# A decoder step on eight cores: head 0 copied raw, a cache page scored later, a projection moved behind the down stage

## The chip, the cores and the metric

The kernel runs on 8 cores of one Trainium2 chip. Each core has a TensorE for matmuls (PE; PEld in the profile is its loading of weights), a VectorE (DVE), a ScalarE (ACT), a GpSimd (POOL) and a SyncE (SP), which here issues the weight transfers. The engines run side by side, each works through its own list in order, and they meet at semaphores. Matmuls write to PSUM in eight banks; all else is in SBUF. The metric is the time of one execution in microseconds, that of the slowest core.

## The reference

One layer of a hybrid decoder is computed for 512 prompt tokens and 8 sample tokens, all in float32:

```python
z = rmsnorm(h, g_mix) @ w_in            # 2048 -> 5 x 1024 columns
q, k, v, u, vc = split(z)               # 8 heads or groups of 128 each
q, k = rmsnorm(q, g_q), rmsnorm(k, g_k) # per head
u, vc = gelu(u), layernorm(gelu(vc))    # per group
o_sb = stick_breaking(q, k, v)          # prompt: causal; sample: 1024 cached keys in 8 pages of 128
o_cm = u * (tril(w_s) @ vc + b_s)       # inside chunks of 128 tokens
h = h + concat(rmsnorm(o_sb), rmsnorm(o_cm)) @ w_out
f = rmsnorm(h)
h = h + (silu(f @ w_gate) * (f @ w_up)) @ w_down          # 5632 hidden columns
h = h + sigmoid(rmsnorm(h) @ w_ple_gate) * (p @ w_ple_proj)
```

Sigmoid attention of the stick-breaking kind needs no softmax: each key takes a share of what the later keys have left.

## The kernel before

**Tiles and stages.** Each core owns 64 prompt tokens and one sample token, 65 rows, and works through all the weights; keys and values are made for all 512 tokens on every core. The weights come as 206 units of 1.05 MB (128 rows by 2048 columns), in the order of the list `UNITS`, into the slots of a ring. SP issues each unit's load as soon as the slot's last reader has released it, and the order is fixed by `plan_ring`. Some slots are open only for a stretch of the list: two middle slots until the unit `MIDDLE_UNTIL`.

A matmul is done in three parts to keep float32 precision: ACT copies one half unit (a job) into a high part (`split_high`, L667), DVE subtracts it to get the low part (`split_low`, L930), and PE multiplies high by high, high by low, and low by high. The input x has been split in the same way. Small products (a first head's q and u, c, the projection of p) run plainly on float32, without a split.

The stages are these:
- head 0: k, q and u piece by piece as x comes in (`first_head`), with q and u in PSUM, features by tokens;
- heads 1 to 7: k in two jobs (`k_job`), sums of squares of the head before (`norm_sums`), its own q and u rows (`own_rows`), c of the head before (`c_tile`), its scores (`scores`), and q and u turned (`turn_rows`), 23 us a head;
- the value stage, eight steps j of two jobs, between which the chunk gating, the sample's eight pages of cached keys (gathered by POOL's DMA queue, multiplied and summed by DVE in `score_page`) and the attention weights are fitted in;
- attention times values, the output projection, the feed-forward stage in 11 chunks of gate and up, the down stage of 44 units, and 16 `ple` units for the last gate.

**Norm of x.** The rows of x are not normalised ahead of the matmuls; the root of their sum of squares `r_x` is multiplied in later. ACT squares x piece by piece (`square_x`), DVE adds the eight pieces (L970) and their two halves to `ssq` (L971), PE sums `ssq` over the partitions (`x_sums`, L1282 and L1298, in the middle of head 1's second k job), and ACT takes the roots (L671, L672). Head 0's q and u wait in PSUM for that: u is multiplied with `r_x` by `take_u` (L1002), q is squared, normed and written by `normalise`. `own_rows` of head 1 uses the same PSUM columns and so waits for both.

**Value stage.** Lists of what DVE does between the jobs of step j (`first`, `middle`, `last`) fix the order. Page 7 stands at the end of step 3, followed by the bias on the sample's scores (L1056). The gating (`gate_mixed`, L1113 to L1120) stands at the start of step 4, then the splits of v5. ACT squares the gated `o_cm` (L774) and PE sums it (`cm_sums`, L1282). `keep_sample` (L1063) closes step 4, and PE sums what it leaves (`sum_later_sample`, L1475 and L1477).

**Projection and end.** The two p units stand ahead of the gate units of chunks 7 and 9. `project(a)` (four times) runs behind a job named by `P_AT`, and ACT takes its result to SBUF (`take_proj`) six jobs later. Behind the last down job ACT splits the first `ple` job, copies four `down` banks (L886), PE turns them (L1669), POOL adds them to h, ACT and DVE split the result to `g_hi` and `g_lo` and take the squares of h (L903) for the last norm. The `ple` jobs come in pairs; behind the third pair (job 4) PE sums the squares.

Of the kernel before, what the change touches and what calls it, by code (L numbers as in the profile page):

```python
# [63 lines left out]
P_CHUNKS = (7, 9)  # L64
# [34 lines left out]
P_AT = {CHUNK_JOBS * n + 2 * half + 1: 2 * i + half for i, n in enumerate(P_CHUNKS) for half in range(2)}  # L99
TAKE_P = {job + 6: a for job, a in P_AT.items()}  # L100

# [35 lines left out]
MIDDLE_FROM, MIDDLE_UNTIL = ("v", 6), ("gate", 24)  # L137
# [66 lines left out]
def build(nc, w_units, x_t, x_own, p_t, cache_k, cache_v, page_table, g_mix, g_out, g_ffn, g_ple, g_q, g_k, ln_g,  # L204
          ln_b, w_s_t, b_s, sb_bias, w_s00, b_s0, key_mask, mix_mask, y_t, k_t, v_rows, v_s_t, chunk_v_t):
    with ExitStack() as ctx:
# [230 lines left out]
        def proj_ps(a):  # L437
            return banks[:, 5 + 2 * (a % 2), 0:4 * WIDE].rearrange("p (k n) -> p k n", n=WIDE)
# [54 lines left out]
        job_used, qu_taken = sem("job_used"), sem("qu_taken")  # L493
# [152 lines left out]
        def _(act):  # L646
# [50 lines left out]

            act.wait_ge(built, 1)
# [11 lines left out]
            def square_q(hd):  # L710
                act.wait_ge(u_ready, hd + 1)
                act.activation(q_sq[:, 0:MINE], q_ps, ACT.Square).then_inc(q_sq_done, 1)
# [78 lines left out]

            square_k(0)
            square_q(0)
            for hd in range(1, HEADS):
                split_high(job_of("q", hd, 0))
                if hd > 1:
                    square_q(hd - 1)
# [76 lines left out]
            for job in range(FFN_BEFORE, FFN_JOBS + PLE_AHEAD):  # L874
                split_high(JOBS + job)
                if job in TAKE_P:
                    take_proj(TAKE_P[job])
# [22 lines left out]
            split_high(PLE_FIRST + PLE_AHEAD + 2)  # L900
            for a in range(GROUPS):
# [15 lines left out]
        def _(dve):  # L917
# [47 lines left out]
            for i in range(1, X_PIECES):  # L965
                if i == 1:
                    split_low(2)
                    split_low(3)
                dve.wait_ge(x_sq_done, i + 1)
                chained(dve.tensor_tensor(x_piece(0), x_piece(0), x_piece(i), ALU.add))  # L970
            dve.tensor_tensor(ssq[:, :], x_piece(0)[:, 0, :], x_piece(0)[:, 1, :], ALU.add).then_inc(ssq_added, 1)  # L971

            dve.wait_ge(r_x_done, 1)
# [15 lines left out]
            def normalise(hd):  # L989
# [7 lines left out]
                dve.scalar_tensor_tensor(out=q[:, hd, :], in0=q_ps, scalar=gain_qs[:, 0:1], in1=norm[:, COLS:],  # L997
                                         op0=ALU.mult, op1=ALU.mult).then_inc(q_done, 1)

            def take_u(hd):  # L1000
                dve.wait_ge(q_sq_done, hd + 1)
                dve.tensor_tensor(u[:, hd, :], u_ps if hd else u_first_ps, r_x[:, own], ALU.mult).then_inc(u_done, 1)  # L1002
# [142 lines left out]
            for hd in range(1, HEADS):  # L1145
                if hd == 1:
                    take_u(0)
                split_low(job_of("q", hd, 0))
                if hd > 1:
                    take_z(hd - 2)  # L1150
                    take_u(hd - 1)
# [3 lines left out]
                if hd == 1:  # L1155
                    take_c(0)
# [3 lines left out]
                if hd > 1:  # L1160
                    take_c(hd - 1)
# [17 lines left out]
                     4: (gate_mixed,), 5: (normalise_cm, oc(0), exponents_sample), 6: (oc(2),),  # L1179
# [3 lines left out]
            last = {1: (page(0), page(1), page(2)), 2: (page(3), page(4)), 3: (page(5), page(6), page(7), bias_sample),  # L1183
# [91 lines left out]
        def _(pe):  # L1275
# [25 lines left out]
            def k_job(hd, part):  # L1301
# [58 lines left out]
            def own_rows(kind, hd):  # L1360

                cols = slice(0, P) if kind == "q" else slice(P, 2 * P)
                if kind == "q":
                    pe.wait_ge(q_done, hd)
                    pe.wait_ge(u_done, hd)
                for part in range(2):
# [55 lines left out]
            def c_tile(i):  # L1422
                pe.wait_ge(*((z_done, i) if i else (r_tok_done, 1)))
                if i == 0:
                    pe.wait_ge(u_done, 1)
# [95 lines left out]
            for hd in range(1, HEADS):  # L1521
                k_job(hd, 0)
                if hd == 1:
                    k_job(hd, 1)
                norm_sums(hd - 1)
# [4 lines left out]
                own_rows("q", hd)  # L1530
                if hd > 1:
# [265 lines left out]
```

## Time and profile before

| quantity | value |
|---|---|
| median of 3 timed runs | 857.95 us (854.87 to 858.41) |
| the profiled execution's own time | 860.38 us |
| its span, slowest core (core 1) | 858.6 us |
| spans of the cores 0 to 7 | 849.4, 858.6, 842.6, 855.0, 853.1, 849.6, 854.1, 847.6 us |
| PE busy | 813.7 us (95%) |
| DVE busy | 576.7 us (67%) |
| ACT busy | 460.5 us (54%) |
| POOL busy | 48.2 us (6%) |
| DMA | 231.86 MB, mean 270 GB/s |

A share of busy time is a mean over the whole span; stages differ. In a timeline a row holds the start, the length, the engine, the line of the kernel, the operation with what it writes and reads (`banks` is PSUM, `splits` holds high and low parts), and, in brackets, how long the engine was idle ahead of it and what released it. The granted clock is 1 at TensorE's 2.4 GHz level and 0.5 at its 1.2 GHz level.

### The profile page before, as it was taken

What the parts mean: (1) busy time and instruction counts of PE and PEld (TensorE: products, weight loads), DVE (VectorE), ACT (ScalarE), POOL (GpSimd) and SP (SyncE); (2) the same over time, 40 slices, a digit from 0 to 9 for tenths busy, and PEclk for the clock granted to TensorE, in tenths of its full rate; (3) what the DMA queues carried; (4) which work ended last, traced back from release to release, by engine and by line L of the source; (5) the groups of instructions that cost most, each with busy time, mean ns of one, the idle gap of its engine ahead of it and who ended that gap; (6) DMA issues with size and microseconds to landing.
All of it is one profiled execution on the core that took longest, in us unless ns stands there. A gap on an engine that the chain in (4) does not pass through costs nothing.

```text
span 858.6 us, 12448 instructions; the slowest of 8 cores (842.6 to 858.6 us)
## 1 busy us (share of the span) xinstructions
PE 813.7 (95%) x5160; PEld 631.2 (74%) x5160; DVE 576.7 (67%) x647; ACT 460.5 (54%) x532; POOL 48.2 (6%) x68
## 2 busy tenths in 40 slices
PE   4889999999999899999999999999997999999798
PEld 4889999998777788999555555565654555444697
DVE  3754334446589556225988998978778777777876
ACT  3734333333444110114877777767666666666784
POOL 4320000000013102000000000000000000000100
PEclk9989999999999999999999999999999999999899
DMA  8866555555234669988999999999999999999990
GB/s 249 236 216 201 198 198 177 175 192 200 99 123 150 215 230 312 341 278 283 313 336 338 338 343 332 340 337 331 344 339 339 331 339 341 330 343 342 336 307 29
DMA packets 36793, 231.86 MB, mean 270 GB/s; under 512 B 5824, under 2 KB 6592, under 8 KB 10496
## 3 DMA queue, kind: packets, MB, share of 16 engines
q1 hardware_dynamic: 33840, 222.11, 76.9%
q0 software_dynamic: 2752, 8.93, 3.4%
q8 instruction: 41, 0.67, 0.3%
q14 instruction: 16, 0.13, 0.1%
q10 hardware_dynamic: 144, 0.01, 0.0%
HBM read 229.97 MB, written 1.07 MB: 269 GB/s over the span
## 4 chain that ended last, share of the span: by engine, by line
PE 64%; DMA 22%; DVE 7%; ACT 3%; issue 2%; SPq 1%; POOL 0%; ACTq 0%; DVEq 0%
PE banks L1288 39%; DMA late_ring<-w_units 13%; DMA ring<-w_units 9%; PE banks L1314 9%; PE banks L1484 7%; PE banks L1322 3%; PE banks L1282 2%; DVE splits L930 2%; ACT splits L667 1%; DVE w_lo_late L930 1%; DVE x_raw L970 1%; PE banks L1559 1%; PE banks L1398 1%; DMA pages<-cache_k,rows 1%; DVE pages L1050 1%
## 5 line engine op out<-in xcount | busy, mean ns | idle before, releaser
L930 DVE TENSOR_TENSOR splits<-late_ring,splits 128x1024 fp32r<-128x1024 f32 x138 | 166.7, 1225 | 43.4 <-ACT splits L667 41.1
L930 DVE TENSOR_TENSOR splits<-ring,splits 128x1024 fp32r<-128x1024 f32 x104 | 125.5, 1222 | 87.7 <-ACT splits L667 86.6
L667 ACT ACTIVATE splits<-late_ring 128x1024 fp32r<-128x1024 f32 x138 | 143.1, 1056 | 71.2 <-PE banks L1288 43.8
L667 ACT ACTIVATE splits<-ring 128x1024 fp32r<-128x1024 f32 x104 | 108.2, 1055 | 136.0 <-PE banks L1288 75.6
L1288 PE MATMUL banks<-splits,f_hi 128*65 128x512 f32 x472 | 147.8, 394 | 0.0
L1288 PE MATMUL banks<-splits,x_hi 128*65 128x128 f32 (+1 forms) x704 | 125.2, 290 | 0.0
L1288 PEld LDWEIGHTS banks<-splits,x_hi 128*65 128x65 f32 (+1 forms) x704 | 89.4, 156 | 10.5 <-issue 0.5
L1288 PEld LDWEIGHTS banks<-splits,f_hi 128*65 128x65 f32 x472 | 63.3, 136 | 42.7
L1288 PE MATMUL banks<-splits,f_lo 128*65 128x512 f32 x236 | 92.8, 393 | 0.0
L1288 PE MATMUL banks<-splits,x_lo 128*65 128x128 f32 (+1 forms) x352 | 92.0, 286 | 0.0
L1288 PE MATMUL banks<-splits,hidden_hi 128*65 128x512 f32 x232 | 74.8, 404 | 9.6 <-DVE hidden L1222 5.9
L930 DVE TENSOR_TENSOR w_lo_late<-late_ring,w_hi_late 128x1024 fp32r<-128x1024 f32 x56 | 67.5, 1223 | 15.5 <-ACT w_hi_late L667 14.6
L1314 PE MATMUL banks<-x_hi,splits 128*128 128x258 f32 x448 | 77.5, 291 | 0.0
L667 ACT ACTIVATE w_hi_late<-late_ring 128x1024 fp32r<-128x1024 f32 x56 | 57.9, 1055 | 20.7 <-DMA late_ring<-w_units 12.7
L1314 PEld LDWEIGHTS banks<-x_hi,splits 128*128 128x128 f32 x448 | 64.7, 196 | 0.0
L1288 PEld LDWEIGHTS banks<-splits,x_lo 128*65 128x65 f32 (+1 forms) x352 | 54.8, 156 | 5.7
L1288 PEld LDWEIGHTS banks<-splits,hidden_hi 128*65 128x65 f32 x232 | 31.0, 138 | 36.3 <-DVE splits L930 16.1
L1288 PEld LDWEIGHTS banks<-splits,f_lo 128*65 128x65 f32 x236 | 32.0, 135 | 22.5
L930 DVE TENSOR_TENSOR w_lo_late<-ring,w_hi_late 128x1024 fp32r<-128x1024 f32 x36 | 43.2, 1221 | 6.6 <-ACT w_hi_late L667 6.3
L1288 PE MATMUL banks<-splits,hidden_lo 128*65 128x512 f32 x116 | 46.5, 401 | 0.0
L1314 PE MATMUL banks<-x_lo,splits 128*128 128x258 f32 x224 | 46.3, 289 | 0.0
L1288 PE MATMUL banks<-w_hi_late,f_hi 128*65 128x512 f32 x116 | 45.7, 394 | 0.0
(252 smaller groups left out, 1218.6 us busy)
## 6 DMA issues: line engine op xcount, KB each, us to landing
late_ring<-w_units SPq DMA_DIRECT2D x106, 1024.0 KB, 20.0
ring<-w_units SPq DMA_DIRECT2D x86, 1024.0 KB
middle_ring<-w_units SPq DMA_DIRECT2D x9, 1024.0 KB, 15.7
x_raw<-x_t SPq DMA_DIRECT2D x7, 516.0 KB, 11.3
brief_hi<-w_units SPq DMA_DIRECT2D x2, 1024.0 KB, 10.5
brief_lo<-w_units SPq DMA_DIRECT2D x2, 1024.0 KB, 11.9
ring<-w_units SPq DMA_DIRECT2D x2, 512.0 KB, 6.4
h<-x_own SPq DMA_DIRECT2D x1, 520.0 KB, 8.5
```

Of the source, the lines that this page charges most:

```text
L667: act.activation(w_high(job), src, ACT.Copy).then_inc(w_hi_done, 1)
L930: dve.tensor_tensor(w_low(job), src, w_high(job), ALU.subtract)\
L970: chained(dve.tensor_tensor(x_piece(0), x_piece(0), x_piece(i), ALU.add))
L1050: chained(dve.tensor_tensor(page, page, q_rows[:, :], ALU.mult))
L1282: return pe.matmul(dst, ones[:, :], src, start=first, stop=last)
L1288: mm = pe.matmul(acc, s, m, start=first and n == 0, stop=last and n == 2, **kw)
L1314: mm = pe.matmul(k_ps(hd)[:, a, :], w, x[:, k, a * HALF:(a + 1) * HALF], start=k == 0 and n == 0, stop=k == KT - 1 and n == 2)
L1322: mm = pe.matmul(acc, block_of(n, k), moving(k), start=k == 0, stop=k == KT - 1)
L1398: mm = pe.matmul(z_ps[:, c * OWN:(c + 1) * OWN], k_ring[:, hd % K_RING, c * P:(c + 1) * P], q[:, hd, 0:OWN], start=True, stop=True)
L1484: mm = pe.matmul(acc, block_of(n, t % 2 * HEADS + hd), wide(moving, hd), start=hd == 0, stop=hd == HEADS - 1)
L1559: mm = pe.matmul(av_ps[:, hd * OWN:(hd + 1) * OWN], v_tok[:, c, hd * P:(hd + 1) * P], z[:, c, hd, :], start=c == 0, stop=c == SLOT_CHUNKS - 1)
```

## The change

**Head 0.** DVE copies head 0's q and u out of PSUM as they are, right behind `first_head`, and counts that in a new semaphore `raw_taken`; u is multiplied with `r_x` in place later, q squared and normed from the copy. So `own_rows` of head 1 waits for the copies alone, and PE runs it ahead of head 0's `norm_sums` and `c_tile`. `x_sums` moves from the fourth block of head 1's second k job to its last. The unit u1 is loaded ahead of c0. DVE splits the two jobs of k1 behind the copies and fits the splits of q1 and u1 between the adds; ACT splits three of these four jobs ahead of the roots.

**Page 7** and the bias go from the end of step 3 to behind the gating in step 4.

**Projection.** The p units come behind the last down unit, `project` runs between and behind the turns of `down`, in the banks that the copies of `down` have emptied, and `take_proj` stands ahead of the squares of h. The two middle slots stay open until unit down 36 rather than gate 24.

```diff
-UNITS = [("k", 0), ("q", 0), ("u", 0), ("k", 1), ("q", 1), ("c", 0), ("u", 1), ("k", 2)]
+UNITS = [("k", 0), ("q", 0), ("u", 0), ("k", 1), ("q", 1), ("u", 1), ("c", 0), ("k", 2)]
...
-    if n in P_CHUNKS:
-        UNITS.append(("p", P_CHUNKS.index(n)))
...
-UNITS += [("down", i) for i in range(FT)]
+UNITS += [("down", i) for i in range(FT)] + [("p", i) for i in range(2)]
...
-MIDDLE_FROM, MIDDLE_UNTIL = ("v", 6), ("gate", 24)
+MIDDLE_FROM, MIDDLE_UNTIL = ("v", 6), ("down", FT - 8)
...
+            for job in range(job_of("q", 1, 0), job_of("q", 1, 0) + 3):
+                split_high(job)
             act.wait_ge(built, 1)
             act.wait_ge(x_sum_ready, 1)
...
             split_high(PLE_FIRST + PLE_AHEAD + 2)
+            for a in range(GROUPS):
+                take_proj(a)
...
+            add_squares(1)
+            dve.wait_ge(u_ready, 1)
+            dve.tensor_copy(q[:, 0, :], q_ps).then_inc(raw_taken, 1)
+            dve.tensor_copy(u[:, 0, :], u_first_ps).then_inc(raw_taken, 1)
+            split_low(2)
+            split_low(3)
+            for i in range(2, X_PIECES - 1):
+                add_squares(i)
+            split_low(job_of("q", 1, 0))
+            add_squares(X_PIECES - 1)
...
-                     4: (gate_mixed,), 5: (normalise_cm, oc(0), exponents_sample), 6: (oc(2),),
+                     4: (gate_mixed, page(7), bias_sample), 5: (normalise_cm, oc(0), exponents_sample), 6: (oc(2),),
...
-                    if (hd, part, b) == (1, 1, 3):
+                    if (hd, part, b) == (1, 1, 7):
                         x_sums()
...
                 if hd == 1:
                     k_job(hd, 1)
+                    own_rows("q", hd)
+                    own_rows("u", hd)
                 norm_sums(hd - 1)
...
             def project(a):
...
-                if a >= 2:
-                    pe.wait_ge(proj_done, a - 1)
+                pe.wait_ge(*((down_done, a + 2) if a < GROUPS - 1 else (final_done, 1)))
...
                 mm.then_inc(down_turned, 1)
+                if a % 2:
+                    project(a // 2)
+            project(2)
+            project(3)
```

On DVE, behind the last low parts of x (`x_lo`) and the sample's column (`xs`), stood before (`splits` here are the two jobs of k1, `x_raw` the squares):

```order
L958 SCALAR_TENSOR_TENSOR x_lo<-x_last,gain_mix,x_hi 128x516 x2
L963 COPY xs<-x_mine 128x16
L930 TENSOR_TENSOR splits<-ring,splits 128x1024 x2
L970 TENSOR_TENSOR x_raw<-x_raw 128x1032 x6
L970 TENSOR_TENSOR x_raw<-x_raw,x_last 128x1032
L971 TENSOR_TENSOR ssq<-x_raw 128x516
L974 TENSOR_SCALAR e_x<-banks 128x516
L977 TENSOR_SCALAR gain_qs<-gain_q 128x1
```

and stands now (the second group of `splits` is q1's first job, the last two are q1's second and u1's first):

```order
L963 SCALAR_TENSOR_TENSOR x_lo<-x_last,gain_mix,x_hi 128x516 x2
L968 COPY xs<-x_mine 128x16
L972 TENSOR_TENSOR x_raw<-x_raw 128x1032
L976 COPY q<-banks 128x65
L977 COPY u<-banks 128x65
L935 TENSOR_TENSOR splits<-ring,splits 128x1024 x2
L972 TENSOR_TENSOR x_raw<-x_raw 128x1032 x5
L935 TENSOR_TENSOR splits<-ring,splits 128x1024
L972 TENSOR_TENSOR x_raw<-x_raw,x_last 128x1032
L985 TENSOR_TENSOR ssq<-x_raw 128x516
L935 TENSOR_TENSOR splits<-ring,splits 128x1024 x2
L990 TENSOR_SCALAR e_x<-banks 128x516
```

One add moved ahead of k1's splits, the two copies stand between, and the sum `ssq` has four more instructions ahead of it.

On DVE in the value stage, from the scoring of page 6 to the first split of v5, stood before (`pages` with `q_rows` is the product of a page, `z_s` its sum, `cm_tmp` and `o_cm` the gating):

```order
L1050 TENSOR_TENSOR pages<-pages,q_rows 128x1024
L1051 TENSOR_REDUCE z_s<-pages 128x8
L1050 TENSOR_TENSOR pages<-pages,q_rows 128x1024
L1051 TENSOR_REDUCE z_s<-pages 128x8
L1056 TENSOR_TENSOR z_s<-z_s,bias 128x64
L1113 TENSOR_TENSOR cm_tmp<-chunk_v,w 128x8
L1115 TENSOR_TENSOR cm_tmp<-banks,b_mix 128x8x64
L1117 TENSOR_TENSOR cm_tmp<-cm_tmp,b 128x8
L1120 TENSOR_TENSOR o_cm<-cm_tmp,u 128x520
L930 TENSOR_TENSOR splits<-ring,splits 128x1024
```

and stands now:

```order
L1066 TENSOR_TENSOR pages<-pages,q_rows 128x1024
L1067 TENSOR_REDUCE z_s<-pages 128x8
L1129 TENSOR_TENSOR cm_tmp<-chunk_v,w 128x8
L1131 TENSOR_TENSOR cm_tmp<-banks,b_mix 128x8x64
L1133 TENSOR_TENSOR cm_tmp<-cm_tmp,b 128x8
L1136 TENSOR_TENSOR o_cm<-cm_tmp,u 128x520
L1066 TENSOR_TENSOR pages<-pages,q_rows 128x1024
L1067 TENSOR_REDUCE z_s<-pages 128x8
L1072 TENSOR_TENSOR z_s<-z_s,bias 128x64
L935 TENSOR_TENSOR splits<-ring,splits 128x1024
```

The gating's four instructions no longer stand behind page 7 but ahead of it, and the bias and v5's split follow page 7.

On ACT behind the last down jobs stood before (the first `splits` is the first `ple` job, `f<-h` the squares of h):

```order
L667 ACTIVATE splits<-late_ring 128x1024
L886 ACTIVATE down<-banks 65x512 x4
L897 ACTIVATE g_hi<-y 128x260
L667 ACTIVATE splits<-late_ring 128x1024
L897 ACTIVATE g_hi<-y 128x260
L667 ACTIVATE splits<-late_ring 128x1024
L897 ACTIVATE g_hi<-y 128x260 x2
L667 ACTIVATE splits<-late_ring 128x1024
L903 ACTIVATE f<-h 128x260 x4
```

and stands now:

```order
L662 ACTIVATE splits<-late_ring 128x1024
L889 ACTIVATE down<-banks 65x512 x4
L900 ACTIVATE g_hi<-y 128x260
L662 ACTIVATE splits<-ring 128x1024
L900 ACTIVATE g_hi<-y 128x260
L662 ACTIVATE splits<-late_ring 128x1024
L900 ACTIVATE g_hi<-y 128x260 x2
L662 ACTIVATE splits<-ring 128x1024
L877 ACTIVATE proj<-banks 128x260 x4
L908 ACTIVATE f<-h 128x260 x4
```

The four copies of the projection, which stood in the feed-forward stage, are ahead of the squares; the split of the first `ple` job stays ahead of the copies of `down`.

## Rows read from the trace of the kernel before

**Rows 1.** Cores: span in us and mean granted TensorE clock.
```profile
core 1: 858.6 us, clock 0.983
...
core 6: 854.1 us, clock 0.983
```

**Rows 2.** Windows, core 1: us, busy PE PEld DVE ACT POOL, clock, DMA, GB/s.
```profile
410.00:796.00 386.00, 374.75 (x1665) 220.19 (x1664) 317.12 (x280) 276.81 (x284) 0.00 (x0) 0.99 1.00 336
```

**Rows 3.** Timeline, PE, core 1, early; start, us, operation, [idle].
```profile
35.65 0.48 PE L1314 MATMUL banks<-x_hi,splits 128*128 128x258 f32 x2
...
47.02 1.14 PE L1282 MATMUL banks<-ssq,ones 128*128 128x258 f32 x4 [3.16 <-DVE ssq L971]
...
68.07 0.48 PE L1314 MATMUL banks<-x_hi,splits 128*128 128x258 f32 x2
```

**Rows 4.** Windows, core 1, behind the wait of rows 3.
```profile
48.00:52.00 4.00, 4.00 (x22) 4.00 (x21) 1.41 (x4) 3.69 (x8) 0.43 (x1) 0.55 1.00 324
```

**Rows 5.** Timeline, PE, core 6, the same stretch.
```profile
37.47 0.48 PE L1314 MATMUL banks<-x_hi,splits 128*128 128x258 f32 x2
...
47.35 1.14 PE L1282 MATMUL banks<-ssq,ones 128*128 128x258 f32 x4 [1.68 <-DVE ssq L971]
...
65.08 0.49 PE L1314 MATMUL banks<-x_hi,splits 128*128 128x258 f32 x2
```

**Rows 6.** Timeline, PE and DVE, core 1, value stage around page 7.
```profile
276.25 1.89 PE L1457 MATMUL banks<-w_mix,vn_tok 128*128 128x64 f32 x16
...
286.46 2.96 PE L1282 MATMUL banks<-cm_tmp,ones 128*128 128x112 f32 x16 [2.79 <-ACT cm_tmp L774]
...
295.70 1.68 PE L1477 MATMUL banks<-soft_s,ones 128*128 128x56 f32 x14
...
281.38 1.23 DVE L1050 TENSOR_TENSOR pages<-pages,q_rows 128x1024 f32<-128x1024 f32 x1 [3.97 <-DMA pages<-cache_k,rows]
...
291.07 0.22 DVE L1063 SCALAR_TENSOR_TENSOR soft_s<-z_s,soft_s 128x64 f32<-128x64 f32 x1
```

**Rows 7.** Timeline, ACT and PE, core 1, behind the down stage.
```profile
796.17 1.06 ACT L667 ACTIVATE splits<-late_ring 128x1024 fp32r<-128x1024 f32 x1 [1.38 <-DMA late_ring<-w_units]
797.13 2.14 ACT L886 ACTIVATE down<-banks 65x512 f32<-65x512 f32 x4
...
803.70 1.33 ACT L903 ACTIVATE f<-h 128x260 f32<-128x260 f32 x4
...
798.00 1.79 PE L1669 MATMUL banks<-ident,down 65*128 65x65 f32 x16
...
811.84 0.34 PE L1288 MATMUL banks<-w_hi_late,g_hi 128*65 128x256 f32 x1 [1.81 <-DVE w_lo_late L930]
```

**Rows 8.** Timeline, DVE and ACT, core 1, squares and roots.
```profile
34.17 2.36 DVE L930 TENSOR_TENSOR splits<-ring,splits 128x1024 fp32r<-128x1024 f32 x2 [2.33 <-ACT splits L667]
36.45 7.57 DVE L970 TENSOR_TENSOR x_raw<-x_raw 128x1032 f32<-128x1032 f32 x6
44.05 2.18 DVE L970 TENSOR_TENSOR x_raw<-x_raw,x_last 128x1032 f32<-128x1032 f32 x1
...
50.73 0.23 DVE L1002 TENSOR_TENSOR u<-banks,r_x 128x65 f32<-128x65 f32 x1 [0.34 <-ACT q_sq L712]
...
48.25 0.69 ACT L671 ACTIVATE r_x<-banks,eps 128x516 f32<-128x516 f32 x1 [7.50 <-PE banks L1282]
```

**Rows 9.** Chain of waits, core 1; start, us, what: one head's q.
```profile
80.95 2.92 PE banks L1288 x48
```

**Rows 10.** Timeline, PE, core 7, value stage.
```profile
282.35 2.04 PE L1282 MATMUL banks<-cm_tmp,ones 128*128 128x112 f32 x16 [1.73 <-ACT cm_tmp L774]
...
290.00 1.68 PE L1477 MATMUL banks<-soft_s,ones 128*128 128x56 f32 x14
```

**Rows 11.** Timeline, PE, core 1, one of the four projections.
```profile
564.45 1.93 PE L1620 MATMUL banks<-p_in_t,late_ring 128*128 128x112 f32 x16
```

More of the change, by code:

```diff
@@ L98 @@
 UP_JOBS = CHUNK_JOBS * FFN_CHUNKS
-P_AT = {CHUNK_JOBS * n + 2 * half + 1: 2 * i + half for i, n in enumerate(P_CHUNKS) for half in range(2)}
-TAKE_P = {job + 6: a for job, a in P_AT.items()}
 def job_of(kind, i, part):
@@ L710, in square_q @@
             def square_q(hd):
-                act.wait_ge(u_ready, hd + 1)
-                act.activation(q_sq[:, 0:MINE], q_ps, ACT.Square).then_inc(q_sq_done, 1)
+                if hd:
+                    act.wait_ge(u_ready, hd + 1)
+                else:
+                    act.wait_ge(raw_taken, 2)
+                act.activation(q_sq[:, 0:MINE], q_ps if hd else q[:, 0, :], ACT.Square).then_inc(q_sq_done, 1)
             def rstd(hd):
@@ L790, in take_rows @@
                 act.activation(qu_rows[0:MINE, :], qu_tok_ps, ACT.Copy).then_inc(qu_taken, 1)
+            split_high(job_of("u", 1, 1))
             square_k(0)
             square_q(0)
-            for hd in range(1, HEADS):
+            take_rows(1)
+            rstd(0)
+            square_k(1)
+            split_high(job_of("k", 2, 0))
+            split_high(job_of("k", 2, 1))
+            for hd in range(2, HEADS):
                 split_high(job_of("q", hd, 0))
-                if hd > 1:
-                    square_q(hd - 1)
+                square_q(hd - 1)
                 split_high(job_of("q", hd, 1))
@@ L996, in normalise @@
                     .then_inc(k_done, 1)
-                dve.scalar_tensor_tensor(out=q[:, hd, :], in0=q_ps, scalar=gain_qs[:, 0:1], in1=norm[:, COLS:],
+                dve.scalar_tensor_tensor(out=q[:, hd, :], in0=q_ps if hd else q[:, 0, :], scalar=gain_qs[:, 0:1], in1=norm[:, COLS:],
                                          op0=ALU.mult, op1=ALU.mult).then_inc(q_done, 1)
@@ L1001, in take_u @@
                 dve.wait_ge(q_sq_done, hd + 1)
-                dve.tensor_tensor(u[:, hd, :], u_ps if hd else u_first_ps, r_x[:, own], ALU.mult).then_inc(u_done, 1)
+                dve.tensor_tensor(u[:, hd, :], u_ps if hd else u[:, 0, :], r_x[:, own], ALU.mult).then_inc(u_done, 1)
             def take_z(hd):
@@ L1182, in _ @@
                       6: (oc(3), value(2)), 7: (value(5), oc(5), value(6))}
-            last = {1: (page(0), page(1), page(2)), 2: (page(3), page(4)), 3: (page(5), page(6), page(7), bias_sample),
+            last = {1: (page(0), page(1), page(2)), 2: (page(3), page(4)), 3: (page(5), page(6)),
                     4: (keep_sample,), 5: (oc(1), value(1)), 6: (value(3),), 7: (value(7),)}
@@ L1362, in own_rows @@
                 cols = slice(0, P) if kind == "q" else slice(P, 2 * P)
-                if kind == "q":
+                if kind == "q" and hd > 1:
                     pe.wait_ge(q_done, hd)
                     pe.wait_ge(u_done, hd)
+                elif kind == "q":
+                    pe.wait_ge(raw_taken, 1)
                 for part in range(2):
@@ L1643, in _ @@
                     turn_hidden(n - 1)
-                if job in P_AT:
-                    project(P_AT[job])
             for job in range(UP_JOBS, FFN_JOBS):
@@ L1681, in _ @@
                 n, at = divmod(job, 8)
+                if n and at == 0:
+                    pe.wait_ge(proj_done, n)
                 acc = gate_ps(n)[:, at // 4 * 256:(at // 4 + 1) * 256]
```

40 lines of the change are left out of this document (20 added, 20 removed).

## Prediction

> **What bounds the kernel now.** I read the cores first [rows 1]: the run is as long as its slowest core, core 1 with 858.6 us, and core 6 stands for the others with 854.1. The whole execution took 860.38 us, so 1.78 lie around the span. It is 2.43 above the median of the timed runs (857.95); I make the sum against the execution and take 2.43 off at the end.
>
> Then the windows by stage [rows 2]. From 410 us to 796 us the DMA engines are busy 1.00 of the time and move 336 GB/s. TensorE (PE) is nearly full too, 374.75 of 386.00 us, but it has gaps and the DMA has none: the weights bound the feed-forward stages. So a microsecond saved ahead of 410 us arrives at the end, one saved on PE between 410 and 796 us does not, and behind 796 us PE and the chain around it count again.
>
> Last the chain of waits and the timelines at the three places of the change. At the start PE waits 3.16 us for the sum of squares `ssq` [rows 3] and then runs at the 1.2 GHz level: the granted clock is 0.55 in 48 to 52 us [rows 4]. Core 6 waits 1.68 us there and keeps its clock [rows 5]. In the value stage VectorE (DVE) waits 3.97 us for page 7 ahead of the gating, and PE waits 2.79 us for what comes of the gating [rows 6]. At the end ScalarE (ACT) waits for the first `ple` unit ahead of its copies of `down` [rows 7].
>
> **Part 1, head 0 raw.** Removed: PE's wait for `ssq` four blocks into k1's second half. It now comes four blocks later, and head 1's q and u stand ahead of head 0's norm.
> Added: DVE copies q and u out of PSUM behind the last matmul of head 0, and the split of k1's first half stands behind the copies. Before, that split was done by 34.17 + 1.2 = 35.4, ahead of PE, which began k1 at 35.65 [rows 3, 8]. Now it begins at about 35.75 + 0.15 (wake-up) and waits for two copies. No row shows a copy of 65 columns out of PSUM; the nearest is the product that reads the same columns, 0.23 us [rows 8]. The bounds are 0 (both copies hidden in the pipe) and 0.46; I take 0.35. With the split of 1.2 and the handover, PE starts k1 at 37.5: a new wait of 1.85 us, on every core, where there was none. The Trainium skill (VectorE: DVE Perf Modes, "The TRN2 errata") gives 120 cycles and one per column for a PSUM source, an estimate of 0.19 us a copy; by that the wait would be 0.1 us longer than with my 0.35, and no row here shows such a copy.
>
> The squares: seven adds of 1.26 us, one of them 2.18 [rows 8], which stood beside GpSimd's work. One is now made ahead of the copies; five, a split, one more and the sum follow the two splits. The sum with its handover took 47.02 - 44.05 - 2.18 = 0.8 [rows 3, 8]. 37.4 + 1.2 + 6.3 + 0.9 + 1.2 + 1.26 + 0.8 gives `ssq` at 49.05 on core 1 and 1.8 later, as its k1 starts [rows 5], on core 6. PE comes to the wait after 15 blocks of k1, where 11 took 47.02 - 3.16 - 35.65 = 8.2 us [rows 3]: 37.5 + 11.1 = 48.6. It waits 0.45 there; with the landing of q1's unit in doubt I take 0.6 on core 6 and 1.0 on core 1.
> Behind it, ACT has u1's first half, the roots, two squares and u1's second half in a row. Roots and squares took from 48.25 to just ahead of 50.73 [rows 8], some 2.3; with two ACT splits of 1.06 [rows 7] and DVE's of 1.2 the second half is ready 5.3 us behind the end of k1 at the latest, where PE needs it after q1 and half of u1, 1.5 x 2.92 = 4.4 us [rows 9]: a wait of 0.9.
> Sum of the new waits: 1.85 + 0.6 to 1.0 + 0.9 = 3.4 to 3.8.
>
> Before, the stretch from the start of k1 to that of k2 took 68.07 - 35.65 = 32.4 us on core 1 [rows 3] and 65.08 - 37.47 = 27.6 on core 6 [rows 5]. Core 6's, less its 1.68 of wait, is 25.9 us of work and small waits ahead of k2, which I leave as they are. So the stretch becomes 25.9 + 3.8 = 29.7 on core 1 and 25.9 + 3.4 = 29.3 on core 6: **core 1 gains 2.7, core 6 loses 1.7**. What a fall of the clock costs: core 1's 32.4 less 27.6 less the 1.5 by which it waited longer, 3.3 here, and 1.6 in the value stage (below). The new 1.85 lies next to core 6's 1.68, behind which the clock held, and below core 1's 3.16, behind which it fell; I give it one half, at 1.7.
>
> **Part 2, page 7 behind the gating.** Removed: the gating's wait for page 7's gather. The gating's last input, PE's mixing, is there at 276.25 + 1.89 = 278.1 on core 1 [rows 6], so its square is done by 281, and PE, which comes at 286.46 - 2.79 = 283.7, no longer waits: 2.79 us. Behind that wait the clock fell: from the column sums to the sample's sums took 295.70 - 286.46 = 9.2 us, on core 7, with a wait of 1.73 and no fall, 290.00 - 282.35 = 7.65 [rows 6, 10]. So **core 1 gains 2.8 + 1.6 = 4.4**, core 7 1.7, and I take 3.0 for core 6.
> Moved: page 7 (wait, product, sum, 2.5 us of work), the bias, and what is queued behind them on DVE: the splits of v5. They start right behind page 7, which lands when it did: 281.38 + 2.5 + 0.2 = 284.1, where the gating still came between. The sample's `keep`, which DVE began at 291.07, is then ready by 290, and PE asks for it 4.4 earlier than at 295.70, at about 291.3 [rows 6]. The cover is 1.3 us; gone, it costs what is missing.
>
> **Part 3, the projection behind the down stage.** Removed: four projections of 1.93 us of PE in the feed-forward stage [rows 11], and their four ACT copies. That stretch is bound by the weights: nothing gained. The two extra ring slots that the middle ring keeps until unit down 36 deepen a queue that is never empty: nothing.
> Moved: the two p units (2 x 1.05 MB) now load behind the last down unit, which so lands 2 x 1.05 MB / 336 GB/s = 6.2 us earlier. But the first `ple` unit has the same bytes ahead of it as before, and ACT splits it *before* it copies `down`: it waited there until 796.17 and copied from 797.13 [rows 7]. The copies therefore do not come earlier. PE, which went from the down stage to the turns at 798.00 without a wait, is through at about 792, waits 5.7 us, and finds its clock at half.
> The Trainium skill (TensorE: Matmul & The Clock Gate, "Architectural detail") calls ACT and DVE strict first-in first-out. By that the copies stay behind the split and the sum is the one below; an ACT that could pass its wait would give the time of the first rival. The trace agrees as far as it goes: the copies start within 1 us of that split's start [rows 7].
> Added behind the copies: PE's 1.8 us of turns and four projections of 1.8 to 1.93 end at 798.0 + 1.8 + 7.4 = 807.2 at full clock. ACT's copy of the last one comes before the squares of h, which started at 803.70 and now start at 807.5 [rows 7]. All that PE waits for at 811.84 hangs on these squares (table load, splits, DVE's sum): 3.8 us later. From there to the end PE is busy throughout, so it is paid in full. One fall on the turns and the first projections adds 1.7. I take **5.5 us lost**, between 3.8 (full clock) and 9 (a fall as core 1 had from 48 us on, 3.3 [rows 4], and another of 1.7 where PE waited 1.81 for job 4 and now waits longer [rows 7]).
>
> **Sum.** Core 1: 858.6 - 2.7 - 4.4 + 5.5 = 857.0. Core 6: 854.1 + 1.7 - 3.0 + 5.5 = 858.3. Several cores stand near core 6 and each has an even chance of a 1.7 us fall, so the slowest is at about 859.2. With 1.78 around the span and less the 2.43: **858.5 us**, no change that a measurement can tell. The gains and the loss are of one size.
>
> **Rivals.**
> 1. Faster: the p units give the down stage its 6.2 us after all, since the turns and projections run while the first `ple` unit still travels. For it: PE is free by 792 and the p units have landed. Against it: ACT's order. The tail would gain 2.4 (6.2 - 3.8) instead of losing 5.5: core 6 854.1 + 1.7 - 3.0 - 2.4 = 850.4, timed 849.8.
> 2. Slower: half clock in the tail. The place is PE behind the copies of `down`: 5.7 us of idle, then turns and all four projections at 1.2 GHz, a longer wait at job 4 and a second fall. For it: both waits of PE over 2.7 us in these rows [rows 3, 6] are followed by a fall. Against it: the fall in the value stage cost only 1.6. Price 9 in the tail and a fall at the start on core 6: 854.1 + 3.4 - 3.0 + 9 = 863.5, timed 862.9. It decides from a tail of about 9.5 us without a fall at the start, 8 with one.
> 3. The gating's stall only changes its name: page 7 now delays v5's splits or the sample's `keep`, and PE waits there. For it: 1.3 us of cover. Against it: nothing in this stretch has been later than page 7 itself. Without part 2's gain core 1 ends at 861.4 and core 6 at 861.3; timed about 861.5.
>
> **Chances.** Forecast 0.50, rival 1 0.15, rival 2 0.22, rival 3 0.13. A measurement of this kernel tells about 0.5% from no change, here 4.3 us: 853.7 to 862.2. All of rival 1 and 0.03 of the forecast lie below; 0.6 of rival 2, a third of rival 3 and 0.1 of the forecast's high end lie above: 0.18 faster, 0.54 same, 0.28 slower. The forecast's own range is 854 to 863; to hold 8 in 10 I reach to rivals 1 and 2: 850 to 866.
>
> **What would show it.** In the changed profile: a PE wait of about 1.9 us for DVE's split at the first matmul of k1, k2 starting near 65 on core 1 and near 67 on core 6. No wait of PE for the square of `o_cm`, and the sample's sums 4 us earlier against the start of the vn turns. ACT's first `ple` split waiting some 5 us for DMA while PE is idle, the copies of `down` right behind it, the squares of h at least 3.8 us further behind those copies than before, and PE's third pair of `ple` jobs 19 to 22 us behind the start of that split instead of 811.84 - 796.17 = 15.7 [rows 7]. The prediction is wrong if the copies of `down` start before the first `ple` unit lands, if k2 starts earlier on core 6 than now, or if the DMA share between 410 and 790 us falls below 0.97, for then the weights do not bound and the projection's removal counts.

## The result, and the profile after

The changed kernel took 878.89 us (median of 4 executions, 868.44 to 945.68) where the kernel before took 857.56 beside it: a ratio of 1.0175, interval 1.0146 to 1.0204. It is slower, and above the forecast's range. In three of the four executions, the profiled one among them, some cores had a mean granted clock between 0.81 and 0.95, as they have in some executions of the kernel before too, and the number can't be understood without that: the ratio leaves out the two longest of them, and the one execution without such cores took 868.44. Timed again on another chip, beside the kernel before, the ratio was 1.0088 (1.0070 to 1.0106), and I take that for the price of the change itself: 7.5 us of 851.9.

The cores view of the changed kernel (span in us, mean granted clock) shows both:

```profile
core 0: 872.7 us, clock 0.952
core 1: 872.9 us, clock 0.949
core 2: 859.7 us, clock 0.986
core 3: 857.3 us, clock 0.985
...
core 6: 864.6 us, clock 0.980
```

Cores 0 and 1 stand apart. The windows view of the same execution, core 1 and then core 3, from 50 to 200 us (us, busy time of PE, PEld, DVE, ACT, POOL, then clock, DMA share, GB/s):

```profile
50.00:200.00 150.00, 149.17 (x1377) 147.60 (x1376) 59.09 (x81) 52.59 (x71) 3.33 (x6) 0.81 0.59 168
...
50.00:200.00 150.00, 148.56 (x1534) 147.36 (x1535) 65.83 (x90) 58.38 (x78) 3.87 (x7) 1.00 0.58 183
```

Both cores are busy throughout, but core 1 gets 1377 matmuls done where core 3 gets 1534. So I read the change from core 3, and compare it with the cores of before.

**Head 1.** The timeline of PE, core 3, changed kernel (start, us, operation, idle before and its releaser), answers rows 3 and 5:

```profile
38.59 0.51 PE L1333 MATMUL banks<-x_hi,splits 128*128 128x258 f32 x2 [1.65 <-DVE splits L935]
...
50.17 1.14 PE L1301 MATMUL banks<-ssq,ones 128*128 128x258 f32 x4 [0.50 <-DVE ssq L985]
...
58.08 0.34 PE L1307 MATMUL banks<-splits,x_hi 128*65 128x128 f32 x2 [0.79 <-DVE splits L935]
...
65.98 0.51 PE L1333 MATMUL banks<-x_hi,splits 128*128 128x258 f32 x2
```

The three new waits are there: 1.65, 0.50 and 0.79 us, where 1.85, 0.6 and 0.9 were forecast. From the end of head 0 (38.59 - 1.65 = 36.94) to the start of k2 it is 29.0 us; the forecast had 29.3 [rows 5]. ACT's high parts of k1 and DVE's part of it, same core:

```profile
31.68 2.01 ACT L662 ACTIVATE splits<-ring 128x1024 fp32r<-128x1024 f32 x2 [0.50 <-DMA ring<-w_units]
...
37.05 0.23 DVE L976 COPY q<-banks 128x65 f32<-128x65 f32 x1 [4.54 <-PE banks L1361]
37.19 0.22 DVE L977 COPY u<-banks 128x65 f32<-128x65 f32 x1
37.32 3.44 DVE L935 TENSOR_TENSOR splits<-ring,splits 128x1024 fp32r<-128x1024 f32 x2
```

The two copies take 0.27 together, since they overlap; I had taken 0.35. The first split begins only behind them, although ACT had its high parts ready by 33.7: that is the 1.65.

**Page 7.** Engine by engine in the value stage, core 3, changed kernel (DVE, ACT, POOL, PE), answering rows 6:

```profile
278.94 1.23 DVE L1066 TENSOR_TENSOR pages<-pages,q_rows 128x1024 f32<-128x1024 f32 x1 [0.71 <-DMA pages<-cache_k,rows]
...
278.26 0.64 ACT L774 ACTIVATE cm_tmp<-o_cm 128x520 f32<-128x520 f32 x1 [0.81 <-DVE o_cm L1136]
...
281.69 1.94 POOL L590 DMA_INDIRECT pages<-cache_v,rows  x1 [2.65 <-DVE z_s L1067]
283.63 0.15 POOL L621 MEMSET cm_tmp<- 128x47 f32 x1
...
283.92 2.53 PE L1301 MATMUL banks<-cm_tmp,ones 128*128 128x112 f32 x16 [1.83 <-POOL cm_tmp L621]
```

The gating no longer waits: its square is done at 278.9, and PE comes to its column sums at 283.92 - 1.83 = 282.1. But PE waits those 1.83 us all the same, for another releaser. Its column sums read 112 columns, of which 47 are spare, and POOL clears those with a memset. The memset stands in POOL's list behind the gather of a value page, and that gather waits for page 7 to be scored. The kernel before had this too (POOL and ACT, core 1, beside rows 6):

```profile
284.13 0.94 POOL L595 DMA_INDIRECT pages<-cache_v,rows  x1 [3.55 <-DVE z_s L1051]
285.07 0.15 POOL L626 MEMSET cm_tmp<- 128x47 f32 x1
...
285.77 0.64 ACT L774 ACTIVATE cm_tmp<-o_cm 128x520 f32<-128x520 f32 x1 [6.75 <-issue]
```

There the memset ended at 285.2 and the square at 286.4, so rows 6 named the square alone.

**The end.** ACT and then PE, core 3, changed kernel, answering rows 7:

```profile
791.66 1.06 ACT L662 ACTIVATE splits<-late_ring 128x1024 fp32r<-128x1024 f32 x1 [7.06 <-DMA late_ring<-w_units]
792.62 2.02 ACT L889 ACTIVATE down<-banks 65x512 f32<-65x512 f32 x4
...
803.87 1.34 ACT L908 ACTIVATE f<-h 128x260 f32<-128x260 f32 x4
...
793.25 1.18 PE L1688 MATMUL banks<-ident,down 65*128 65x65 f32 x8 [5.28 <-ACT down L889]
794.22 3.43 PE L1641 MATMUL banks<-p_in_t,late_ring 128*128 128x112 f32 x16
...
797.98 1.99 PE L1641 MATMUL banks<-p_in_t,late_ring 128*128 128x112 f32 x16
...
811.97 0.33 PE L1307 MATMUL banks<-w_hi_late,g_hi 128*65 128x256 f32 x1 [2.78 <-DVE w_lo_late L935]
```

ACT waits 7.06 us for the first `ple` unit and copies `down` only behind its split; PE idles 5.28 us; the first projection takes 3.43 us where a later one took 1.99; the squares come 11.25 us behind the start of the copies (6.6 before) and the third `ple` pair 20.3 behind the split (15.7 before). The window from 410 to 790 us has a DMA share of 1.00 at 337 GB/s, as rows 2 had.

### The profile page after: what moved, and what is told of

It is laid out like the page before. It is cut to its first block, busy times and chain, and to the rows that moved or that the text cites. A ratio compares the mean times of both kernels' runs of the same rounds, so it can differ in the third digit from the quotient of the medians.

```text
span 872.9 us, 12456 instructions; the slowest of 8 cores (857.3 to 872.9 us)
## 1 busy us (share of the span) xinstructions
PE 827.8 (95%) x5160; PEld 645.4 (74%) x5160; DVE 577.1 (66%) x649; ACT 462.1 (53%) x532; POOL 50.4 (6%) x68
## 4 chain that ended last, share of the span: by engine, by line
PE 70%; DMA 23%; DVE 4%; ACT 2%; issue 1%; SPq 1%; POOL 0%; DVEq 0%; ACTq 0%
PE banks L1307 40%; DMA late_ring<-w_units 15%; PE banks L1333 10%; PE banks L1505 7%; DMA ring<-w_units 5%; PE banks L1341 4%; PE banks L1301 2%; DMA x_raw<-x_t 2%; DVE splits L935 1%; DMA pages<-cache_k,rows 1%; PE banks L1641 1%; ACT splits L662 1%; PE banks L1354 1%; PE banks L1419 1%; PE banks L1581 1%
## 5 line engine op out<-in xcount | busy, mean ns | idle before, releaser
L935 DVE TENSOR_TENSOR splits<-late_ring,splits 128x1024 fp32r<-128x1024 f32 x142 | 171.5, 1223 | 42.5 <-ACT splits L662 39.8
L662 ACT ACTIVATE splits<-late_ring 128x1024 fp32r<-128x1024 f32 x142 | 147.5, 1057 | 72.0 <-PE banks L1307 43.9
L662 ACT ACTIVATE splits<-ring 128x1024 fp32r<-128x1024 f32 x74 | 77.6, 1054 | 142.5 <-PE banks L1307 79.7
L935 DVE TENSOR_TENSOR splits<-ring,splits 128x1024 fp32r<-128x1024 f32 x74 | 91.1, 1242 | 78.0 <-ACT splits L662 77.6
L935 DVE TENSOR_TENSOR w_lo_late<-ring,w_hi_late 128x1024 fp32r<-128x1024 f32 x56 | 67.4, 1222 | 11.6 <-ACT w_hi_late L662 10.9
L1333 PEld LDWEIGHTS banks<-x_hi,splits 128*128 128x128 f32 x448 | 69.3, 214 | 1.8 <-DVE splits L935 1.8
L662 ACT ACTIVATE w_hi_late<-ring 128x1024 fp32r<-128x1024 f32 x56 | 58.4, 1057 | 19.2 <-DMA ring<-w_units 9.8
L935 DVE TENSOR_TENSOR splits<-middle_ring,splits 128x1024 fp32r<-128x1024 f32 x38 | 45.6, 1221 | 8.0 <-ACT splits L662 7.8
L935 DVE TENSOR_TENSOR w_lo_late<-late_ring,w_hi_late 128x1024 fp32r<-128x1024 f32 x36 | 43.4, 1223 | 9.1 <-ACT w_hi_late L662 8.5
L662 ACT ACTIVATE splits<-middle_ring 128x1024 fp32r<-128x1024 f32 x38 | 39.7, 1058 | 16.5 <-PE banks L1307 11.2
```

What stands on the lines that cost most here:

```text
L662: act.activation(w_high(job), src, ACT.Copy).then_inc(w_hi_done, 1)
L935: dve.tensor_tensor(w_low(job), src, w_high(job), ALU.subtract)\
L1333: mm = pe.matmul(k_ps(hd)[:, a, :], w, x[:, k, a * HALF:(a + 1) * HALF], start=k == 0 and n == 0, stop=k == KT - 1 and n == 2)
```

## The experiments

Ratios are to the kernel before, timed beside each kernel on the same chip; kernels in different rows were often on different chips. A cost "on the mean core" is the difference of the median of the eight cores' mean span, from the executions in which every core's mean clock was 0.97 or more.

| kernel | ratio | interval |
|---|---|---|
| part 1 alone, twice | 1.0062; 1.0054 | 1.0023 to 1.0101; 1.0027 to 1.0082 |
| part 2 alone, twice | 1.0024; 0.9992 | 0.9982 to 1.0066; 0.9982 to 1.0003 |
| part 3 alone | 1.0071 | 1.0033 to 1.0109 |
| POOL's memset early, alone | 1.0002 | 0.9988 to 1.0017 |
| part 2 and memset early, twice | 0.9969; 0.9963 | 0.9922 to 1.0015; 0.9948 to 0.9978 |
| part 1, splits of k1 first | 1.0015 | 1.0003 to 1.0028 |
| part 3, copies of down first | 1.0024 | 1.0009 to 1.0040 |
| the change with all three mends | 0.9977 | 0.9965 to 0.9988 |
| part 2, memset early, copies of down first | 1.0005 | 0.9993 to 1.0017 |

**The parts alone.** Each is the kernel before with the hunks of one part. Part 1, then part 2, then part 3:

> Part 1 of the change alone (head 0's q and u copied raw, head 1's q and u ahead of head 0's norm). Theory: PE waits 1.65 us for DVE's split at the start of k1 on every core, k2 starts 27.4 us behind that start, and so some 2 us later than before on the cores whose clock held before; the cores that had a fall gain 2 to 3. The slowest core is 0 to 3 us later: 857 to 861 us. Theory of the clock: the granted clock of 0.81 that a pair of cores showed from 44 to 203 us comes with this part, since PE then runs from k1 on without a pause on all cores; some executions will show a pair with a mean clock of 0.95 and a span 15 us longer. Rival: the pair's clock has nothing to do with part 1, and no execution here shows it.

> Part 2 alone (page 7 and the bias behind the gating). Theory: no gain, because PE's column sums also wait for a POOL memset of spare columns (cm_tmp, 47 columns) that stands in POOL's list behind the gather of a value page, and that gather waits for page 7 to be scored. PE's wait ahead of the column sums stays at 1.7 to 3 us, its releaser becomes POOL's memset, and the time is 856 to 859. Rival (the prediction's): the wait of PE is gone, the sample's sums come 2 to 4 us earlier on every core and the time is 853 to 856.

> Part 3 alone (p units behind the last down unit, projection behind the down stage). Theory: the copies of down wait behind the split of the first ple job, 7 us for DMA; the turns and projections take 10 us instead of 1.8, the squares of h start 11.3 to 12 us behind the copies instead of 6.9, the third pair of ple jobs 19.5 to 20 us behind them instead of 14.9; every core ends 5 us later: 862 to 864 us. Rival: the weights stage gives back some of its 6.2 us, and the time is 857 to 859.

By the ratios part 1 costs 4.6 to 5.3 us, part 2 nothing that can be told, part 3 6.1. But three of the executions that count for part 1 had two cores at a mean clock near 0.95. On the mean core part 1 costs 3.5 and then 3.4 us (its three waits come to 2.9), part 3 5.0, and the whole, on a chip of its own, 7.4. The parts so add up to some 8.5; the 1 us between is less than these few executions can tell. Part 3's rival, that the weights stage gives something back, fell; so did the half of part 1's theory that ties the clock of 0.81 to it, since the kernel before had cores with a mean clock below 0.97 in 19 of 30 executions on that chip as well.

**Two waits on page 7.** The memset goes ahead of the value pages:

```diff
+            pool.wait_ge(vn_done, HEADS + 1)
+            pool.memset(cm_tmp_wide[:, HEADS * MINE:], 0.0).then_inc(spare_cleared, 1)
             for pg in (2, 3, 0, 1):
                 load_v_page(pg)
-            pool.wait_ge(vn_done, HEADS + 1)
-            pool.memset(cm_tmp_wide[:, HEADS * MINE:], 0.0).then_inc(spare_cleared, 1)
```

With part 2, without it, and part 2 alone again:

> Part 2, and POOL's memset of the spare columns ahead of the gathers of value pages instead of behind them. Theory: now the wait of PE ahead of the column sums is gone (under 0.3 us), the sample's sums follow the mixing by 16 to 17 us instead of 16.4 to 19.4, and the time is 2 to 4 us below that of before: 853.5 to 856. Rival: the wait moves on to the next reader of page 7 (the sample's keep or v5's splits), and the time is that of before.

> The kernel before with POOL's memset ahead of the value pages and page 7 where it was. Theory (two waits on page 7): PE's column sums wait for ACT's square of the gated o_cm, which waits for page 7 through DVE's order; the memset is early and changes nothing: PE waits 1.5 to 2.8 us there as before, the time is that of before within 0.15%. Rival: the memset alone was the last to come, and this takes 3.7 us off, as page 7 and memset together did.

> Page 7 behind the gating alone, again, beside the memset alone. Theory: PE waits 1.7 to 2.5 us for POOL's memset; ratio 0.999 to 1.001. Rival: the memset ends before the square did, by about 1 us, and that is gained: 0.9985.

Part 2 and memset, core 3, from a second timing (POOL, ACT, PE):

```profile
274.48 0.15 POOL L624 MEMSET cm_tmp<- 128x47 f32 x1
...
277.32 0.64 ACT L774 ACTIVATE cm_tmp<-o_cm 128x520 f32<-128x520 f32 x1 [0.82 <-DVE o_cm L1120]
...
280.99 1.93 PE L1282 MATMUL banks<-cm_tmp,ones 128*128 128x112 f32 x16
...
288.53 1.68 PE L1477 MATMUL banks<-soft_s,ones 128*128 128x56 f32 x14
```

No wait, no fall: 288.53 - 280.99 = 7.5 us to the sample's sums, against 9.2 and 7.65 in rows 6 and 10. The memset alone and page 7 alone, core 3 of each:

```profile
274.24 0.16 POOL L624 MEMSET cm_tmp<- 128x47 f32 x1
...
284.05 3.76 PE L1282 MATMUL banks<-cm_tmp,ones 128*128 128x112 f32 x16 [3.08 <-ACT cm_tmp L774]
```

```profile
280.78 0.16 POOL L626 MEMSET cm_tmp<- 128x47 f32 x1
...
281.08 2.80 PE L1282 MATMUL banks<-cm_tmp,ones 128*128 128x112 f32 x16 [2.15 <-POOL cm_tmp L626]
```

Each edit alone leaves the other wait in place and gains nothing that can be told. Together they gain 3.2 us (1.9 to 4.4): both waits hang on page 7, one through DVE's list and one through POOL's. The second timing of the pair, which settles it:

> Part 2 with POOL's memset ahead of the value pages, once more beside the other two. Theory: 3.7 to 4.3 us below the kernel before, ratio 0.995 to 0.996, and no more falls of pairs than in the kernel before. Rival: the first measurement was lifted by its chip, and the ratio is 0.998 to 1.000 like that of the kernel that also had the copies of down moved.

**The pause at k1.** DVE splits k1 ahead of the raw copies:

```diff
             add_squares(1)
+            split_low(2)
+            split_low(3)
             dve.wait_ge(u_ready, 1)
...
-            split_low(2)
-            split_low(3)
```

> Part 1 with DVE's splits of k1 ahead of the two raw copies instead of behind them. Theory: PE's 1.65 us at the start of k1 and its 0.5 ahead of the sums of ssq go, k2 starts 2 us earlier than with part 1 alone, and the time is 852.5 to 854, about that of before. Rival: the price of part 1 sits behind k1 (the late halves of u1, head 0's norm and c uncovered), and the time stays at 855.

The ratio is 1.0015 where part 1 had 1.0054 and 1.0062; on the mean core the cost goes from 3.4 to 1.2 us, about the theory's 2, and what stays lies behind the start of k1, as the rival had it. PE of core 3 of this kernel:

```profile
37.38 0.48 PE L1338 MATMUL banks<-x_hi,splits 128*128 128x258 f32 x2
49.14 1.14 PE L1306 MATMUL banks<-ssq,ones 128*128 128x258 f32 x4 [0.68 <-DVE ssq L990]
57.04 0.34 PE L1312 MATMUL banks<-splits,x_hi 128*65 128x128 f32 x2 [0.82 <-DVE splits L940]
```

The 1.65 is gone. The wait for `ssq`, which the theory had gone too, is 0.68 on this core, and the wait for u1's second half stays. In the opposite direction, the kernel before with the pause put in:

```diff
             for i in range(1, X_PIECES):
-                if i == 1:
+                if i == 5:
+                    dve.wait_ge(u_ready, 1)
                     split_low(2)
                     split_low(3)
```

> The kernel before, with DVE's two splits of k1 held until head 0's last matmul and four of the seven adds of squares made ahead of them: the pause of PE at the start of k1 without the raw copies, the new order or the projection. Both theories: PE waits 1.3 to 1.6 us at the start of k1 and no more for ssq; the time without a fall is 851.5 to 853.5. Theory (the pause): pairs of cores at 0.81 from about 44 us on in at least a third of the executions. Rival (something else in part 1 or 3): no more than in the kernel before on the same chip.

The ratio is 1.0036 (1.0023 to 1.0050), some 3 us. The pause came out longer than meant, 1.5 to 3.7 us over the cores, since DVE also waited for squares there. PE of cores 4 and 5, and their windows:

```profile
40.48 0.80 PE L1315 MATMUL banks<-x_hi,splits 128*128 128x258 f32 x2 [3.63 <-DVE splits L930]
41.00:45.00 4.00, 4.00 (x21) 4.00 (x20) 3.93 (x4) 0.00 (x0) 2.24 (x2) 0.50 0.95 349
...
40.66 0.51 PE L1315 MATMUL banks<-x_hi,splits 128*128 128x258 f32 x2 [1.68 <-DVE splits L930]
41.00:45.00 4.00, 4.00 (x36) 4.00 (x35) 3.97 (x3) 0.00 (x0) 3.57 (x3) 1.00 0.91 330
```

The wait of 3.63 on core 4 was followed by a clock of 0.50, the 1.68 on core 5 by 1.00. So this price is that of a longer pause and of some falls, and not of 1.65 us alone.

**The copies of down first.** ACT splits the first `ple` job behind its four copies of `down`:

```diff
-            for job in range(FFN_BEFORE, FFN_JOBS + PLE_AHEAD):
+            for job in range(FFN_BEFORE, FFN_JOBS):
                 split_high(JOBS + job)
...
                 act.activation(down[0:MINE, a * 512:(a + 1) * 512], banks[0:MINE, a, :], ACT.Copy).then_inc(down_done, 1)
+            split_high(PLE_FIRST)
```

> Part 3 with ACT's copies of down ahead of its split of the first ple job. Theory: the 5 us in which PE waits for the copies go, since turns and projections then run while the first ple unit still travels; the third pair of ple jobs comes 5 us earlier than in part 3 alone; the time is 853 to 855, 0.5 to 2.5 above before. Rival: the 7 us of projections are paid in the tail wherever they stand, since PE is the bound from the first ple unit on, and the time stays at 858.

From 1.0071 to 1.0024, some 4 us, and 2 above before: what the theory said. ACT, PE and DVE of core 1 of this kernel:

```profile
782.67 1.08 ACT L879 ACTIVATE down<-banks 65x512 f32<-65x512 f32 x2 [2.00 <-PE banks L1284]
...
787.88 1.06 ACT L662 ACTIVATE splits<-late_ring 128x1024 fp32r<-128x1024 f32 x1 [2.74 <-DMA late_ring<-w_units]
...
784.36 1.99 PE L1615 MATMUL banks<-p_in_t,late_ring 128*128 128x112 f32 x16
...
788.97 1.23 DVE L926 TENSOR_TENSOR splits<-late_ring,splits 128x1024 fp32r<-128x1024 f32 x1 [6.86 <-ACT splits L662]
790.11 1.42 DVE L1245 TENSOR_TENSOR h<-h,banks 128x260 f32<-128x260 f32 x4
```

Now PE projects at 784.4, while the unit still travels. The rest is put down to DVE's order: its split of that job stands ahead of the adds to h, so these wait until 790.1. On the kernel before, where the first `ple` unit comes right behind the last down unit, the same edit only does that harm:

> The kernel before with page 7 behind the gating, POOL's memset ahead of the value pages, and ACT's copies of down ahead of the split of the first ple job; head 0 and the projection as before. Theory: 3.7 to 4.3 us from the value stage and up to 1 from the copies: 847 to 848.5 beside 852.5, the best of all. Rival: the copies' place changes nothing, 848.1 as with the memset alone.

The gain of page 7 and memset is gone (1.0005 in place of 0.9963). PE of core 0 at its first `ple` matmuls, in the kernel before and then in this one:

```profile
794.89 0.69 PE L1288 MATMUL banks<-splits,g_hi 128*65 128x256 f32 x2 [2.84 <-DVE splits L930]
...
793.70 0.69 PE L1289 MATMUL banks<-splits,g_hi 128*65 128x256 f32 x2 [5.83 <-DVE splits L931]
```

On all eight cores the wait grows from 2.84 to 5.83 us, by the 3 us that were lost, while the value stage keeps its gain: PE has no wait ahead of the column sums on any core.

**All mends, and the whole again.** The change with the three mends, with two of them (the pause left in), with one (splits of k1 first), the change itself twice more, and part 1 alone again:

> The whole change with the three mends: POOL's memset ahead of the value pages, k1's splits ahead of the raw copies, the copies of down ahead of the first ple split. Theory: +0.8 for part 1, -4.3 for part 2, +1.5 for part 3 against before: ratio 0.996 to 0.999. Rival: a gain in the value stage is lost again in the stage that the weights bound, and the ratio is 1.00 to 1.005.

> The whole change with POOL's memset ahead of the value pages and the copies of down ahead of the first ple split, but with the pause at k1 left in. Theory (the pause): most executions have a pair of cores at 0.81 and a slowest core of 865 to 870, although nothing else is left to lose; an execution without one takes 852 to 853, 2 more than with the splits first. Rival: no more falls than in the kernel before.

> The changed kernel with DVE's splits of k1 ahead of the raw copies, and nothing else mended. PE then goes into k1 without its pause of 1.65 us. Theory (the pause): pairs at 0.81 become as rare as in the kernel before, and what is left is the price of the tail and of the late head work, 861 to 863 us beside 852.5 of before: a ratio of 1.010 to 1.012. Rival: the falls go on, and the ratio stays above 1.02.

> The changed kernel as a whole, timed again beside the kernel before. Theory: its cost is the sum of the parts measured alone (part 1 +2.9 us, part 2 +0.9, part 3 +6.2 on the slowest core): 10 us, a ratio of 1.010 to 1.014 in executions in which no pair of cores falls to 0.81. Rival: the parts make each other worse, and the ratio is above 1.016.

> The changed kernel once more, as the reference for the three runs beside it. Theory (the pause): the wait of 1.65 us at the start of k1, after which all cores start again at full rate at nearly the same time, brings pairs of cores down to a granted clock of 0.81 from about 44 to 204 us; most executions show such a pair and a span of 870 to 876, few or none are without one. Rival (chance): the falls come as often as in the kernel before on the same chip.

> Part 1 alone once more (it has the pause). Theory (the pause): pairs at 0.81 in at least half of the executions, from 44 us on; without one 855, a ratio of 1.003. Rival: as often as in the kernel before on the same chip.

All mends: 0.9977, as forecast. With the pause, on another chip: 1.0005 (0.9987 to 1.0024), 2.4 us more. Without the pause but with nothing else mended: 1.0089 (1.0060 to 1.0117), no better than the change beside it (1.0088). On the mean core it costs 5.6 us and the change 7.4, so the pause seems to be gained on most cores and not on the slowest; five executions of each are too few to be sure. In the profiled one the slowest is core 6 (857.8 us), PE and its window:

```profile
50.74 1.14 PE L1301 MATMUL banks<-ssq,ones 128*128 128x258 f32 x4 [2.80 <-DVE ssq L985]
...
52.00:58.00 6.00, 6.00 (x64) 6.00 (x65) 2.28 (x4) 4.06 (x8) 0.00 (x0) 0.72 0.72 255
```

Without the pause PE comes earlier to the sums of `ssq`: core 6 waits 2.80 us there and then has a clock of 0.72; the other cores wait 0.92 at most. With the pause all eight wait 0.34 to 0.48 in the profile of `after_third`. Whether the slowest core loses it this way in the other executions is not shown. The change on the chip of after_again read 1.0268 (1.0250 to 1.0287), above its rival's 1.016, with cores at a mean clock of 0.95 or less in all seven executions; it can't be held against the sum of the parts.

So the theory of the pause, that it brings on the clock of 0.81, was tested by counts of executions with a core whose mean clock was below 0.97. On two chips the kernels with the pause had it in 7 of 7 and 9 of 19 executions, the kernels without it in 12 of 65 and 2 of 41. On two others there was no difference: 8 of 14 against 38 of 64, and 7 of 19 against 10 of 26. The theory isn't shown; what brings a core down to 0.81 stays open, and no part of the change is charged with it.

The lowest ratio is that of part 2 with the memset, 0.9963 (0.9948 to 0.9978). The change with all three mends, 0.9977 (0.9965 to 0.9988), is not told apart from it.

## Why the prediction was wrong

**Part 1: the waits were right, the core was not.** The forecast for the stretch, 29.3 us, was measured at 29.0. The step that failed is "core 1 gains 2.7, core 6 loses 1.7". It set that stretch against core 6, which had a wait of 1.68 of its own. Of the eight cores before, five took 24.8 to 26.0 from k1 to k2 and lose 3 us or more. And "core 1 gains 2.7" was booked as if core 1 always had its long wait for `ssq`: it belonged to that execution's order of arrivals. With the same head 0, part 2 alone has its longest such wait on core 5 (2.98 us), and part 3 alone has none above 1.20. Measured for part 1 alone on the mean core: 3.5 and 3.4 us lost. Two small sums do not come out as written: the terms for u1's second half, 2.3 + 2 x 1.06 + 1.2, give 5.6 and not 5.3 us, so a wait of 1.2 (measured 0.79); and two copies at the estimate of 0.19 us come to 0.38, which is 0.03 above 0.35 and not 0.1 (measured 0.27 for both).

**Part 2: the step that failed is "PE, which comes at 283.7, no longer waits".** The sum had -4.4 and -3.0 us for it; measured was nothing. The wait of rows 6 named ACT's square because that came last. The second semaphore of the same instruction, POOL's memset, came 1.2 us earlier and hung on page 7 too. Rival 3 had the right outcome (the stall changes its name) by a wrong road: it looked for a later reader of page 7 on DVE, and left out POOL's queue, where the memset stands behind a gather that waits for page 7's scoring.

**Part 3: as forecast.** 5.5 us, measured alone 6.1 by the ratio and 5.0 on the mean core; the idle time of PE (5.28, forecast 5.7), the half clock behind it (0.50 from 793 to 795 us on core 3), the order of ACT, the squares and the third `ple` pair (20.3, forecast 19 to 22) all came out, and no gain from the stage that the weights bound was to be seen. The Trainium skill (TensorE: Matmul & The Clock Gate, "Architectural detail") says that ACT works strictly in order; the experiment that moved the split behind the copies agrees, since the copies then started at 782.7 on core 1, 5 us ahead of that split.

**The sum.** With 3.1 for part 1, as on a core that had no long wait before, and 0 for part 2, core 6 would have been put at 854.1 + 3.1 + 5.5 = 862.7. Its span in the profiled execution, at a clock of 0.98, was 864.6. Of the 2 us between, 1.2 are the wait ahead of the column sums, which on core 6 was 1.93 us before, for ACT's square, and 3.08 now, for POOL's memset; the rest is not accounted for by any step. By this sum the misses of parts 1 and 2 alone would have left the time inside the range. The execution without the low clock took 868.4, outside it by 2.4; that hangs on one core (866.6 us, the next has 861.5), and why is open: on the other chip the change cost only 7.5. The median, 878.89, lies between two executions in which two cores had a mean clock of 0.95, which the forecast did not consider at all.

## What to carry to other kernels

Before an instruction's wait is booked as gained, list all of its semaphores and find for each what stands ahead of its sender on that engine's queue: two of them can hang on one event, and then neither edit gains alone. Take a stage's cost before from the median of all cores and not from the one that was slowest in the profiled execution, whose stall need not be there the next time. When a transfer is put behind another, look for the engine that waits in order on the later one ahead of work that is ready.

## What the runs showed of the hardware

A third granted clock, 0.81, beside the two levels of 2.4 and 1.2 GHz: in the changed kernel's profile cores 0 and 1 had 1.00 in 40 to 44 us, 0.81 in 48 to 52 and from there on, and 1.00 again in 204 to 208, with PE busy on both sides of the rise. In the profile of after_again six cores, four of one die and two of the other, were at 0.81 from 60 to 200 us. The Trainium skill (TensorE: Matmul & The Clock Gate, "Seeing it yourself") gives 13/16 of the clock as the state of a peak-current limiter that takes a whole die and is held as long as the load lasts. The level agrees (13/16 is 0.8125). The rest does not in the first of these profiles: cores 2 and 3 of the same die had 1.00 from 50 to 200 us, and the clock came back under load. It cost cores 0 and 1 some 13 us (872.8 against 859.7, the median of the other six).
